# A decoder step on one core: four cache copies issued as one early batch, first sliding keys and values loaded later

## What was changed

The four copies of the widest cache that were issued in the second feed-forward product, at the ends of its first three quarters, are issued together behind unit 3 of the 12 block units of the first. The loads of the first sliding keys (`load_kv(0)`, 1 MiB, SyncE) go behind the first nine units of input weights; those of the first values (`load_kv(1)`, 0.75 MiB, GpSimd) go behind the gate rows, with a wait for the tenth input product in place of the layer before.

```diff
@@ block.sync
                 for t in range(8):
                     load_tile(t)
-                load_kv(0)
-                todo = [(2 * u - 7, z_unit, u) for u in range(0 if l else W_SLOTS, NZ // 2)] + [(2 * (U_CMP + c) - 7, cmp_unit, c) for c in range(2)]
+                todo = [(9.5, load_kv, 0)] + [(2 * u - 7, z_unit, u) for u in range(0 if l else W_SLOTS, NZ // 2)] + [(2 * (U_CMP + c) - 7, cmp_unit, c) for c in range(2)]
@@ block.gpsimd
                     if k == 1:
-                        pool.wait_ge(ff2_mm.sem, ff2_mm.after(l, -4))
+                        pool.wait_ge(z_mm.sem, z_mm.after(l, 10))
...
                 for t in range(8):
                     load_tile(t)
-                load_kv(1)
...
                                    gate_dram[4 * b:4 * b + 4].rearrange("t (h r) -> h t r", r=3)).then_inc(g_ld.sem, 16)
+                load_kv(1)
                 for t in range(8, 24):
                     load_tile(t)
@@ block.scalar
                     if n % 4 == 1:
                         roll(cache_dil_w512, d512_sample, slice(n // 4 * 2 + 2, n // 4 * 2 + 4))
+                    elif n == 3:
+                        for p in range(4, 8):
+                            roll(cache_dil_w2048, d2048_sample, slice(p, p + 1))
                 for q in range(3):
                     act.wait_ge(ff2_mm.sem, ff2_mm.after(l, 4 * q + 4))
                     if q:
                         act.wait_ge(ff2_ev.sem, ff2_ev.after(l, q))
                     A.copy(p1_kept, bank(bank_set(q)[0], 0, HALF)).then_inc(p1_ev.sem, 1)
-                    roll(cache_dil_w2048, d2048_sample, slice(q + 4, q + 5))
-                roll(cache_dil_w2048, d2048_sample, slice(7, 8))
```

## The computation

```python
D_MODEL = 1024; D_FF = 4096; DEPTH = 2; DEC_BATCH = 8; DEC_SEQ = 4; PAST_LEN = 1024
# per layer
z = jnp.einsum('btd,dn->btn', x, w_in) + b_in
...
y_nsa = nsa_mixer(q_nsa, full, win, q_pos, win_q_idx, g_nsa, rel_bias, cmp_pe, cmp_w1, cmp_b1, cmp_w2)
y_dil = dilated_mixer(q_dil, dil_all, dil_q_idx, rel_bias)
gm = jax.nn.sigmoid(g_merge)
mixed = gm[:, :, 0] * (y_nsa @ w_br_nsa) + gm[:, :, 1] * (y_dil @ w_br_dil)
x = layer_norm(DN_ALPHA * x + mixed @ w_o, ln1_g, ln1_b)
h = jnp.square(jax.nn.relu(x @ w_ff1))
x = layer_norm(DN_ALPHA * x + h @ w_ff2, ln2_g, ln2_b)

new_win = win[:, -min(NSA_WINDOW, win.shape[1]):]
new_dil = [d[:, -min(w, d.shape[1]):] for d, (w, _) in zip(dil_all, DIL_CONFIGS)]
```

## Baseline

| | |
|---|---|
| time, median of 3 (lowest, highest) | 1428.98 us (1425.98, 1435.67) |
| profiled execution: its own time, its span | 1434.2 us, 1432.5 us |
| mean granted TensorE clock | 0.975 |
| busy: TensorE, VectorE, ScalarE, GpSimd | 1330.0, 566.1, 324.2, 158.7 us |
| chain that ended last: TensorE, DMA | 83%, 6% |
| DMA: moved, mean rate | 288.61 MB, 201 GB/s |

### Profiler output for the unedited kernel

The page is one execution under the profiler, slowest core; times in us unless marked ns, Lnnn a source line. Parts: engine busy times, 40 slices in busy tenths (PEclk is TensorE's granted clock), DMA queues, the critical chain, the costliest instruction groups (busy, mean ns, idle before and its releaser), DMA issues.

```text
span 1432.5 us, 25667 instructions
## 1 busy us (share of the span) xinstructions
PE 1330.0 (93%) x9986; PEld 1144.0 (80%) x9986; DVE 566.1 (40%) x1265; ACT 324.2 (23%) x889; POOL 158.7 (11%) x268
## 2 busy tenths in 40 slices
PE   7899978999999999999699998799999999999985
PEld 4577766767768999999687786577776799999985
DVE  1122244544413466643031224454443235665403
ACT  1112243243310321100031222523332112210003
POOL 2100234200000000000301114330000010000000
PEclk9999999999999999999799999899999999999997
DMA  9986555686674577567955655667756746765650
GB/s 275 253 244 195 145 166 129 190 299 216 203 232 176 175 235 236 206 207 235 250 174 159 192 146 182 153 186 254 260 188 201 243 127 205 251 226 202 232 177 34
DMA packets 212789, 288.61 MB, mean 201 GB/s; under 512 B 14187, under 2 KB 201789, under 8 KB 211389
## 3 DMA queue, kind: packets, MB, share of 16 engines
q1 hardware_dynamic: 193573, 190.25, 43.9%
q10 hardware_dynamic: 9047, 71.53, 13.7%
q0 software_dynamic: 10048, 25.19, 6.6%
HBM read 277.03 MB, written 72.49 MB: 244 GB/s over the span
## 4 chain that ended last, share of the span: by engine, by line
PE 83%; DMA 6%; DVE 4%; SPq 3%; ACT 2%; issue 2%; DVEq 0%; ACTq 0%
PE psum L1807 75%; PE psum L1811 8%; DMA w_ring<-in_w_ff 3%; DMA w_ring<-in_w_in 2%; SPq L538 1%; DMA yT<-in_cache_nsa_kv 1%; DVE pt L1593 0%; SPq L585 0%; SPq L610 0%; SPq L565 0%; SPq L526 0%; DVE logit L1484 0%; SPq L533 0%; ACT xT L1252 0%; DVE logit L1649 0%
## 5 line engine op out<-in xcount | busy, mean ns | idle before, releaser
L1807 PE MATMUL psum<-arena,w_ring 128*128 128x144 f32 (+2 forms) x3040 | 420.1, 297 | 22.0 <-DMA w_ring<-in_w_ff 20.3
L1807 PEld LDWEIGHTS psum<-arena,w_ring 128*128 128x128 f32 x3040 | 399.8, 192 | 35.4 <-DMA w_ring<-in_w_ff 20.7
L1807 PE MATMUL psum<-xT,w_ring 128*128 128x288 f32 (+1 forms) x1472 | 363.6, 400 | 10.3 <-DMA w_ring<-in_w_in 6.8
L1807 PEld LDWEIGHTS psum<-xT,w_ring 128*128 128x128 f32 x1472 | 265.6, 191 | 84.2 <-issue 10.5
L1807 PE MATMUL psum<-arena 128*128 128x144 f32 (+4 forms) x1114 | 157.4, 302 | 0.0
L1807 PEld LDWEIGHTS psum<-arena 128*128 128x128 f32 (+2 forms) x1114 | 135.6, 189 | 9.3 <-issue 7.6
L1377 DVE TENSOR_SCALAR arena<-psum,prmc 128x288 f32<-128x288 f32 x36 | 18.6, 518 | 128.1 <-PE psum L1807 128.1
L1728 DVE TENSOR_TENSOR arena<-w_ring 128x512 f32<-128x512 f32 x48 | 33.1, 691 | 67.7 <-PE psum L1807 67.7
L927 POOL TENSOR_TENSOR arena<-arena 128x144 f32<-128x144 f32 x24 | 11.7, 487 | 424.6 <-DVE arena L1708 423.4
L1811 PE MATMUL psum<-ident,regrouped 128*128 128x128 f32 x364 | 56.3, 286 | 2.5 <-ACT regrouped L979 2.0
L1593 DVE COPY pt<-psum 128x512 f32<-128x512 f32 x28 | 19.4, 692 | 85.4 <-PE psum L1811 85.4
(11 more groups left out here) (299 smaller groups left out, 1528.3 us busy)
## 6 DMA issues: line engine op xcount, KB each, us to landing
w_ring<-in_w_ff SPq DMA_DIRECT2D x64, 1024.0 KB, 5.6
w_ring<-in_w_in SPq DMA_DIRECT2D x44, 1024.0 KB, 5.9
out<-in_cache_dil_w ACTq DMA_DIRECT2D x8, 1984.0 KB
w_ring<-in_w_o SPq DMA_DIRECT2D x8, 1024.0 KB, 7.1
out<-in_cache_nsa_win ACTq DMA_DIRECT2D x8, 992.0 KB
pages<-in_cache_nsa_kv POOLq DMA_DIRECT2D x32, 192.0 KB, 3.6
pages<-in_cache_nsa_kv SPq DMA_DIRECT2D x32, 192.0 KB, 4.8
arena<-in_cache_dil_w SPq DMA_DIRECT2D x46, 128.0 KB, 4.6
```

The source lines that it names most:

```text
L1807: return T.matmul(out, w, x, start=start, stop=stop, **kw)
```

## Forecast, written ahead of the run

The prediction took TensorE, busy 93% of the span, to set the time. From 1429 us it took 20.3 and 4 us off and added 20 us, giving about 1424 us, range 1405 to 1440.

## Timing with the edit

The kernel now needs 0.86% more time.

The changed kernel takes 1442.62 us (median; 1438.55 to 1445.13), the kernel before 1429.13 us: a ratio of 1.0086, 95% interval 1.0043 to 1.0128. It is slower by about 0.9%.

What follows compares the result with a forecast made beforehand.

Steps and rivals of the forecast that it cites:

- copies that go ahead of the weights: In the feed-forward products, copies precede queued weights: at layer 1's end 5 MiB took 17.84 us, 3.6 us per MiB.
- All three terms of the sum: Feed-forward waits at both layers' ends -20.3 us, first layer's input-weight wait -4 us, four copies in each first product +20 us.
- Waits at the layers' ends: Ends of layers 0 and 1: both TensorE waits for feed-forward weights vanish, -20.3 us together.
- The start: First layer: loading 1.75 MiB of sliding keys and values later shortens the 6.8 us input-weight wait, -4 us.
- The batch: First feed-forward product, behind unit 3: four copies, 8 MiB, stall TensorE about 10 us per layer, +20 us.
- the slower outcome: First product: narrower copy queues too, 11 MiB in 39 us, 18 us stall per layer, start gains nothing: 1445 us; slower 0.16.

## Review

### Why the prediction was wrong

The prediction was 1424 us, from a gain of 24 us and a loss of 20 us; the measured time is 1442.62 us. The mechanism, copies that go ahead of the weights, was named rightly. All three terms of the sum were too small, and the largest error was in the loss: by the traces 34 us were gained and 45 us lost, 3 of them outside the products that the copies touch.

**Main cause.** Four copies of 2 MiB, issued at once behind unit 3 of the first feed-forward product, hold the DMA engines longer than the three units of weights then in the ring last (21 us of work). The next unit of weights landed 38.3 us after its issue, TensorE stood 15.5 us in layer 0 and 15.9 us in layer 1, and with what hangs on that each layer lost 21 us. With the batch alone the kernel took 1453.3 us, with the later loads alone 1421.88 us, against 1429.93 us for the kernel before in the same comparison. With the same copies one at a time (behind units 3, 7 and 11 and in the second product) it took 1398.3 us, without a wait for feed-forward weights.

**Waits at the layers' ends: right that they go, too small.** In the kernel before, TensorE stood twice for the last unit of feed-forward weights, 20.3 us together, beside two copies issued with it. These waits were forecast to vanish, for 20.3 us. They did, for 25.4 us (16.9 and 8.5). The matmuls behind each wait had run at the lower of the two clock levels: in layer 0 a group of 64 took 10.87 us there and 8.00 us now.

**The start: right, too small.** Later keys and values were to shorten the wait of 6.8 us for input weights by 4 us. It went altogether, and 8.9 us were gained by 210 us into the first layer; alone, these loads made the kernel 8 us faster.

**The batch: 10 us per layer forecast, 21 measured. This is the step that failed.** The forecast took the batch and the unit behind it, 9 MiB at 3.6 us per MiB, 32 us, less the 21 us that the ring holds. That sum was good for what it counted: with the narrower cache's copy moved out of the way, the unit landed after 32.8 us in layer 0, the two waits were 10.2 and 9.5 us and the kernel took 1430.86 us. What it left out:

- The narrower cache's copy, 2 MiB, goes out two units, 16 us, behind the batch (533.86 and 549.79 us), when the batch still needs some 10 us (its last packets started at 560.2 us). The forecast put it into the slower outcome, as if it might join. By its place in the code, and at the forecast's own 3.6 us per MiB (29 us for the batch), it had to. It made each wait 5.9 us longer.
- Issuing four copies kept ScalarE for 3.43 us, and TensorE waited 1.9 us in each layer for the small copy behind them.
- Behind each wait the granted clock was at the lower level again (0.52 over 5.3 us in layer 0). That cost 2.4 us: eight matmul records took 2.29 us for 1.14, and sixteen 3.40 for 2.12.

For layer 0 this makes 15.5 + 1.95 + 0.4 (a wait for VectorE) + 2.4 = 20.3 of the 20.9 us.

The forecast's slower outcome, 1445 us, is close to the measured time, and its step was the right one: 11 MiB in 39 us, where 38.3 us were measured. That the total came so close is in part luck. It had nothing gained at the start, where 8.9 us were gained, and a stall of 18 us per layer, where 21 us were lost; the two errors go against each other.

**The copies go ahead of the weights: right, and the packets show how.** A copy's packet of 64 KiB takes 2.9 us, a weight's of 1 KiB takes 46 ns, and fewer than two weight packets started for each packet of a copy (264 to 149). In the kernel before, at the end of layer 1, copy packets started in groups of 16, and once the weights had come up 16 to 32 of their packets went with each group. With the same bytes in runs of 2 KiB the turns were one for one (364 copy packets to 387 weight packets), the units landed in 9.7 us and TensorE waited for no feed-forward weights. The kernel still took 1431.94 us, since issuing those copies held ScalarE for 16.27 us.
The Trainium skill, on its page "DMA: Bandwidth & Descriptors", section "Queues, rings and completion order", says that each DMA engine goes round the queues that have work and switches at packet boundaries, a packet being about 9 to 17 descriptors. The turns agree with the trace. The length does not: if each record of the trace is one descriptor, a turn here was one large record against one or two small ones (16 copy packets, one for each of the 16 engines, with 16 to 32 weight packets).

### What to carry to other kernels

A background copy beside a stream of loads is to be priced by how long it holds the DMA engines at a stretch, against how long the buffered loads last: copies of 2 MiB one at a time were free, although the DMA engines were already busy 0.71 of the time in that product; 8 MiB in one batch cost 21 us per layer. Count into the stretch all that is issued before it ends, and the total besides: where copies and loads together need the whole stage, spacing alone may not be enough (with the same four copies in two pairs the kernel took 1420.25 us, and the DMA share read 1.00). A long wait of TensorE costs more than its length: behind the waits for feed-forward weights of 6 to 16 us, 2 to 3 us went to the slow clock, which are also gained where such a wait goes.

### What had not been expected

- Many short runs still under way are dear for the engine that issues the next copy: four copies of 1024 runs of 2 KiB held ScalarE for 16.27 us, the same four in large packets for 3.43 us. The number of runs in one copy is not what costs: the first two took 0.59 and 1.01 us, the third and fourth 6.46 and 8.12 us. What exactly the engine waits for there was not tested.
- Runs of 2 KiB slowed the batch less than their number suggests: in layer 0 its packets started over 28.3 us (533.3 to 561.6), against 22.8 us in large ones (537.5 to 560.2), for 4096 packets in place of 128 and with the weights let through beside them.
